# Gated-delta recurrence: the next round's front moved into the levels, and levels two to four of both directions issued together on four 64x64 quarters

**Profile.** One profiled execution on the slowest core, in us unless ns is written; L12 is line 12 of the kernel. 1 busy time (PEld: TensorE's weight loads), 2 busy tenths in 40 slices (PEclk: granted clock), 3 DMA queues, 4 the chain that ended last, 5 costly groups with the idle time before them and its releaser, 6 DMA issues.

```text
span 2283.6 us, 37010 instructions
## 1 busy us (share of the span) xinstructions
PE 2212.3 (97%) x14690; PEld 1790.0 (78%) x14690; DVE 870.6 (38%) x1533; ACT 793.4 (35%) x1256; POOL 1013.7 (44%) x469
## 2 busy tenths in 40 slices
PE   6999999989999999999999999999999999899999
PEld 5789867777678888878878888887888887658999
DVE  4566566565511311353471131133122113665212
ACT  3445444433432132232233223224222221554453
POOL 0357622343344444434434444443444444205888
PEclk9999999999999999999999999999999999999999
DMA  8335476455443333325324333322423333203666
GB/s 283 93 105 159 136 259 223 148 187 206 155 153 124 93 93 96 97 102 184 92 93 157 113 99 92 92 92 83 166 93 94 93 99 92 71 19 112 186 190 186
DMA packets 90931, 297.56 MB, mean 130 GB/s; under 512 B 8992, under 2 KB 21664, under 8 KB 90400
## 3 DMA queue, kind: packets, MB, share of 16 engines
q1 hardware_dynamic: 90640, 295.05, 40.1%
q10 hardware_dynamic: 144, 0.34, 0.1%
HBM read 294.31 MB, written 1.05 MB: 129 GB/s over the span
## 4 chain that ended last, share of the span: by engine, by line
issue 55%; POOL 23%; PE 16%; DVE 2%; DMA 1%; ACT 1%; POOLq 1%; SPq 1%; DVEq 0%; ACTq 0%
POOL w_lo L571 23%; PE bank L599 3%; PE bank L603 3%; PE bank L600 3%; PE bank L643 2%; PE bank L1614 1%; PE bank L1625 1%; DVE gdn_outer L1984 1%; PE bank L1593 1%; PE bank L1067 1%; PE bank L1530 1%; DMA first_mods<-in_modstream 0%; DVE gdn_outer L1986 0%; PE bank L1637 0%; POOLq L576 0%
## 5 line engine op out<-in xcount | busy, mean ns | idle before, releaser
L571 POOL TENSOR_TENSOR w_lo<-w_raw,w_hi 128x1024 fp32r<-128x1024 f32 x379 | 923.1, 2439 | 1091.0 <-ACT w_hi L839 1090.6
L599 PE MATMUL bank<-n_hi,w_lo 128*128 128x512 f32 (+1 forms) x2216 | 789.0, 356 | 12.7 <-POOL w_lo L571 5.7
L603 PE MATMUL bank<-n_lo,w_hi 128*128 128x512 f32 (+1 forms) x2216 | 782.5, 353 | 2.5 <-DVE n_lo L757 2.1
L600 PE MATMUL bank<-n_hi,w_hi 128*128 128x512 f32 (+1 forms) x2216 | 781.6, 353 | 0.0
L839 ACT CAST w_hi<-w_raw 128x1024 fp32r<-128x1024 f32 x383 | 402.6, 1053 | 764.2 <-PE bank L603 740.3
L599 PEld LDWEIGHTS bank<-n_hi,w_lo 128*128 128x128 f32 x2216 | 416.4, 188 | 91.4 <-issue 16.6
L603 PEld LDWEIGHTS bank<-n_lo,w_hi 128*128 128x128 f32 x2216 | 416.4, 188 | 69.7 <-DVE n_lo L757 4.1
L600 PEld LDWEIGHTS bank<-n_hi,w_hi 128*128 128x128 f32 x2216 | 416.7, 188 | 63.2
L2390 DVE TENSOR_TENSOR prod<-silu,bank 128x512 f32<-128x512 f32 (+1 forms) x88 | 54.5, 620 | 717.8 <-PE bank L603 710.6
L599 PE MATMUL bank<-g_hi,w_lo 128*128 128x512 f32 (+1 forms) x768 | 283.2, 369 | 1.7 <-DVE g_lo L2381 1.7
L603 PE MATMUL bank<-g_lo,w_hi 128*128 128x512 f32 (+1 forms) x768 | 282.9, 368 | 0.0
(11 more groups left out here) (386 smaller groups left out, 1878.7 us busy)
## 6 DMA issues: line engine op xcount, KB each, us to landing
w_raw<-in_stream SPq DMA_DIRECT2D x383, 512.0 KB, 3.6
late<-in_modstream SPq DMA_DIRECT2D x56, 512.0 KB, 4.6
mod_raw<-in_modstream SPq DMA_DIRECT2D x48, 512.0 KB, 5.9
w_raw<-in_modstream SPq DMA_DIRECT2D x48, 512.0 KB, 6.0
first_mods<-in_modstream SPq DMA_DIRECT2D x6, 1024.0 KB, 10.8
h<-in_tokens SPq DMA_DIRECT2D x2, 1024.0 KB, 6.2
first_mods<-in_modstream SPq DMA_DIRECT2D x4, 512.0 KB, 9.1
consts<-in_consts SPq DMA_DIRECT2D x1, 1152.0 KB, 5.9
```

Source lines behind the costliest of these rows:

```text
L571: nc.gpsimd.tensor_tensor(w_lo[:, slot, :], w_raw[:, slot, :], w_hi[:, slot, :].bitcast(F32), ALU.subtract).then_inc(w_lo_ready, 1)
L599: nc.tensor.matmul(out_ap, wl, hi, start=start, stop=False)
L600: nc.tensor.matmul(out_ap, wh, hi, start=False, stop=False)
L603: return nc.tensor.matmul(out_ap, wh, lo, start=False, stop=stop)
```

**Timings so far.**

| | us |
|---|---|
| runs shown, median (lowest, highest) | 2294.05 (2288.71, 2294.27) |
| profiled execution, own time | 2285.42 |
| its span on the core | 2283.6 |
| recurrence, left L1614 of r0 to the last output product | 273.44 to 527.45 |

**Computes.**

```python
def _gated_delta_rule(q, k, v, g, beta, s0):
    decay = jnp.exp(jnp.where(incl, g[..., :, None] - g[..., None, :], -jnp.inf))
    kb = k * beta
    a_mat = jnp.where(strict, jnp.einsum('bhncd,bhnsd->bhncs', kb, k) * decay, 0.0)
    rhs = jnp.concatenate([v * beta, kb * jnp.exp(g)[..., None]], axis=-1)
    sol = lax.linalg.triangular_solve(eye + a_mat, rhs, left_side=True, lower=True, unit_diagonal=True)
    qk = jnp.einsum('bhncd,bhnsd->bhncs', q, k) * decay
    ...
    def step(state, inp):
        v_new = u_i - jnp.einsum('bhcd,bhdv->bhcv', w_i, state)
        o_i = (jnp.einsum('bhcd,bhdv->bhcv', q_i, state) + jnp.einsum('bhcs,bhsv->bhcv', qk_i, v_new))
        state = state * jnp.exp(gl_i)[..., None, None] + jnp.einsum('bhcd,bhcv->bhdv', k_i, v_new)
        return state, o_i
```

**Patch.** The change rearranges the recurrence and its waits; the arithmetic is the same.

1. `left_both` and `right_both` issue levels 2 to 4 for both directions in one group. BWD's halves are crossed (`crossed`): BWD's results of `left` go to the other half of PSUM rows, so that the four products of one head lie on four different 64x64 quarters. BWD's transpose at levels 1 to 3 becomes two instructions of 64 rows, which swap the halves of `xc`.
2. `sums(r + 1)` moves in front of `keys_state`. `gram` of r1 and r5 moves behind level 3's left of r0 and r3, `gram` of r4 in front of r3's level 2. `masked_gram`, the decay and the query decay of the next round move into the present one; `decayed_blocks` is cut out of `first_blocks`. The query decay gets a second buffer.
3. `MOD_SLOTS` is two parts in each of six slots.
4. On POOL `beta_masks(r + 1)` (L1894) moves in front of `low_half` (r0) and `values`.

```diff
-    MOD_SLOTS = {"first": 2, "half": 4, "last": 2, "key": 4}
+    MOD_SLOTS = {"first": 2, "left2": 2, "right2": 2, "half": 2, "last": 2, "key": 2}
...
+        def crossed(d, i):
+            return half(1 - i) if d == BWD else half(i)
+
+        def left_both(r, li):
+            batches = per_batch(r)
+            for n, d, t, hs, b0, gc in batches:
+                if li == 2:
+                    pe.wait_ge(p_lev, nth(2, r, 0, d))
...
+                pe.wait_ge(d_xm, nth(5, r, li - 1, d))
+            for j in range(4):
+                for n, d, t, hs, b0, gc in batches:
...
+                    for i in range(2):
+                        last = nc.tensor.matmul(upper(b0 + 1, crossed(d, i))[:, j], a_li[half(i), j],
+                                                w["xtc"][half(i), j], start=True, stop=True)
+                    if j == 3:
+                        last.then_inc(g_p1, 1)
+
+        def right_both(r, li):
+            batches = per_batch(r)
+            for n, d, t, hs, b0, gc in batches:
+                pe.wait_ge(a_t1, nth(6, r, li - 1, d))
+                pe.wait_ge(d_xt, nth(5, r, li - 1, d))
...
-            for d in (FWD, BWD):
-                left(r, 2, d)
-            for d in (FWD, BWD):
-                right(r, 2, d)
-            for d in (FWD, BWD):
-                left(r, 3, d)
+            elif r == 3:
+                for d in (FWD, BWD):
+                    gram(pe, 4, d)
+            left_both(r, 2)
+            some_mods(r, "left2")
+            right_both(r, 2)
+            some_mods(r, "right2")
+            left_both(r, 3)
+            if r in (0, 3):
+                for d in (FWD, BWD):
+                    gram(pe, r // 3 * 4 + 1, d)
...
-            for d in (FWD, BWD):
-                right(r, 3, d)
-            for d in (FWD, BWD):
-                left(r, 4, d)
+            right_both(r, 3)
+            left_both(r, 4)
+            if r + 1 < len(ROUNDS):
+                for d in (FWD, BWD):
+                    sums(pe, r + 1, d)
             for d in (FWD, BWD):
                 keys_state(r, d)
-            for d in (FWD, BWD):
-                right(r, 4, d)
+            right_both(r, 4)
...
             for d in (FWD, BWD):
-                if r + 1 < len(ROUNDS):
-                    gram(pe, r + 1, d)
-                    sums(pe, r + 1, d)
                 new_values(r, d)
... (ACT, behind level 4's copies)
+            if more:
+                for d in (FWD, BWD):
+                    decay_argument(r + 1, d)
+                if ROUNDS[r + 1][0] >= 2:
+                    for d in (FWD, BWD):
+                        query_decay(r + 1, d)
+                decay(r + 1, FWD)
             for n, d, t, hs, b0, gc in batches:
                 act.wait_ge(g_p1, nth(6, r, 4, d))
                 nc.scalar.copy(W[d]["t1c"], upper(b0 + 1, width=BLK)).then_inc(a_t1, 1)
+            if more:
+                decay(r + 1, BWD)
... (POOL)
+            if r + 1 < len(ROUNDS):
+                beta_masks(r + 1)
             if r == 0:
                 low_half(pool, N_IN + 2, (N_IN + 2) % RING)
             values(r)
... (DVE)
-                    tt(w["pt"][:], w["pt"][:], kept_qk(r, d) if shared(r) else b4(b0), ALU.mult).then_inc(d_pt, 1)
+                    tt(w["pt"][:], w["pt"][:], kept_qk(r, d), ALU.mult).then_inc(d_pt, 1)
+            if more:
+                for d in (FWD, BWD):
+                    masked_gram(dve, r + 1, d)
             for d in (FWD, BWD):
                 add_level(r, 4, d)
... (DVE, behind the copies of the 32-blocks, before those to xt)
+            if more:
+                for d in (FWD, BWD):
+                    decayed_blocks(r + 1, d)
... (DVE, the end of the round)
-            if more:
-                masked_gram(dve, r + 1, FWD)
-            values_decay(r, FWD)
-            if more:
-                masked_gram(dve, r + 1, BWD)
-                first_blocks(r + 1, FWD)
-            values_decay(r, BWD)
-            if more:
-                first_blocks(r + 1, BWD)
+            for d in (FWD, BWD):
+                if more:
+                    first_blocks(r + 1, d)
+                values_decay(r, d)
```

More of the change, by code:

```diff
@@ L1627, in right @@
             last.then_inc(g_p2, 1)
+        def crossed(d, i):
[5 more added lines that the diff above has]
+                    pe.wait_ge(p_lev, nth(2, r, 0, d))
+                elif li == 3:
+                    pe.wait_ge(p_lev, nth(2, r, 1, d))
+                pe.wait_ge(d_xm, nth(5, r, li - 1, d))
+            for j in range(4):
+                for n, d, t, hs, b0, gc in batches:
+                    w = W[d]
+                    a_li = w["a2"] if li == 2 else w["al"][:, li - 3]
+                    for i in range(2):
[8 more added lines that the diff above has]
+                pe.wait_ge(d_xt, nth(5, r, li - 1, d))
+            for j in range(4):
+                for n, d, t, hs, b0, gc in batches:
+                    w = W[d]
+                    for i in range(2):
+                        last = nc.tensor.matmul(packed(b0 + 1, half(i))[:, j], w["xc"][crossed(d, i), j],
+                                                w["t1h"][crossed(d, i), j], start=True, stop=True)
+                    if j == 3:
+                        last.then_inc(g_p2, 1)
         def keys_state(r, side):
@@ L1788, in decay, with query_decay @@
             last.then_inc(a_dist, 1)
+        def decay(r, side):
+            n, d, t, hs, b0, gc = per_batch(r)[side]
+            w = W[d]
             act.wait_ge(a_dist, n + 1)
             nc.scalar.activation(w["dec"][:], w["dec"][:], ACT.Exp, scale=-1.0).then_inc(a_dec, 1)
-        def query_decay(r):
-            for n, d, t, hs, b0, gc in per_batch(r):
-                m = n - X_BATCH0
-                if m >= 2:
-                    act.wait_ge(g_o, m - 1)
-                nc.scalar.activation(W[d]["qdec"][:], b4(b0), ACT.Exp).then_inc(a_qd, 1)
+        def query_decay(r, side):
+            n, d, t, hs, b0, gc = per_batch(r)[side]
+            m = n - X_BATCH0
+            if m >= 4:
+                act.wait_ge(g_o, m - 3)
+            nc.scalar.activation(query_room(r, d)[:], b4(b0), ACT.Exp).then_inc(a_qd, 1)
         def tail_copy(r, li, side):
@@ L1823, in act_recur @@
             with_x = step_ >= 2
-            keep_gram(r, FWD)
+            if r == 0:
+                keep_gram(0, FWD)
             tail_copy(r, 1, FWD)
             mods_copied(r, "first")
-            keep_gram(r, BWD)
+            if r == 0:
+                keep_gram(0, BWD)
             tail_copy(r, 1, BWD)
@@ L1953, in flat, with decayed_blocks @@
             return ap.rearrange("p j c -> p (j c)")
-        def first_blocks(r, side):
+        def decayed_blocks(r, side):
             n, d, t, hs, b0, gc = per_batch(r)[side]
@@ L1985, in add_level @@
             dve.wait_ge(d_xm, nth(5, r, li, d))
-            nc.vector.transpose(flat(w["xc"]), flat(w["xtc"])).then_inc(d_xt, 1)
+            if d == BWD and li < 4:
+                for i in range(2):
+                    last = nc.vector.transpose(flat(w["xc"])[half(1 - i)], flat(w["xtc"])[half(i)])
+            else:
+                last = nc.vector.transpose(flat(w["xc"]), flat(w["xtc"]))
+            last.then_inc(d_xt, 1)
         def outputs(r):
@@ L2021, in dve_recur @@
         for d in (FWD, BWD):
+            decayed_blocks(0, d)
             first_blocks(0, d)
@@ L2025, in dve_recur @@
             with_x = step_ >= 2
+            more = r + 1 < len(ROUNDS)
             late = r and ROUNDS[r - 1][0] == 2
@@ L2034, in dve_recur @@
                 state_sum(r - 1, FWD)
+            turned_groups(r, "left2")
             for d in (FWD, BWD):
                 add_level(r, 2, d)
+            turned_groups(r, "right2")
             if r:
```

116 lines of the change are left out of this document (68 added, 48 removed).

**Estimate beforehand.** The prediction took the levels as latency-bound, with the two directions hiding each other, not TensorE-bound. It summed +8.8 (r0), +1.0 (clock) and +2.0 (r1 to r7) to 11.8 us, giving 2306 us on a 2294.05 median; range 2299 to 2314.

**After the run.** Slower: a run takes 0.85% more time than it did.

The changed kernel takes 2307.26 us (median of 5 runs, 2303.06 to 2311.56), the kernel before beside it 2288.71 (5 runs, 2286.04 to 2294.27): ratio 1.0085, 95% interval 1.0066 to 1.0104. It is slower by 18.6 us. The forecast was 2306. That nearness flatters the working: it forecast +11.9 us, and put that on a median of 2294.05 that further runs of the kernel before do not repeat (2288.71 here, 2286.4 to 2287.5 in the later comparisons). By the difference it was 6.7 us short.

What follows compares the result with a forecast made beforehand.

Steps and rivals of the forecast that it cites:

- The overlap of the quarters: Joined groups of levels 2 to 4: four 64x64 quarters overlap, so 32 records issue in 0.47 to 0.5 us.
- The level's period: Joined levels: both directions wait for the slower, so a level takes 3.7 us against 2.56.
- r1 to r5: Recurrence rounds r1 to r5: changes of -0.3, +1.3, +0.6, -1.3 and -1.7 us from levels, moved work and filler.
- r3's step: Round r3: as r2, Gram of r4 and r5 moved into the levels, less tail Gram and r4's starting wait: +0.6 us.
- r6 and r7: Last two recurrence rounds: r6 +1.1 us; r7, with no next round, +2.3 us.
- r0: First recurrence round: filler between levels waits for late DMA parts, +8.8 us, plus 1.0 for the lower clock.
- the second half of BWD's transpose: Joined levels: the extra instruction, at most 0.45 us, is covered by right's wait for ACT and costs nothing.
- The clock: Behind r0's idle stretch: a few products run at 1.2 GHz, costing 1.0 us (0 to 2.5).
- TensorE as the bound: Rival, levels of r1 to r7: filled gaps hide latency and overlapped issue wins, -11 or 2283 us; chance 0.14.
- r0's wait hidden: Rival, r0: its wait stays hidden or is avoided, leaving +2 to +3, 2296 us; chance 0.12.
- No overlap: Rival, joined groups: quarters do not overlap, each of six groups a round takes 0.45 more, 2327 us; chance 0.06.

Runs made afterwards that it cites:

- e3: Changed kernel with BWD's halves not crossed, so joined groups use two quarters, and BWD's transpose one instruction: +33.8 us against the kernel before.
- e10: Kernel before with levels 2 to 4 joined and an unread product of 480 columns in each otherwise empty gap: +16.1 us against the kernel before.
- e1: Changed kernel with r0's filler back in its old slots (first 2, half 4, last 2, key 4): +13.3 us against the kernel before.
- e2: Changed kernel with POOL doing `low_half` ahead of `beta_masks` in r0: +15.9 us against the kernel before.
- e6: Changed kernel with eight unread 128x128x512 products in r0's wait between filler parts 18 and 19: +14.7 us against the kernel before.
- e4: Changed kernel with levels alternating between directions, BWD's transpose one instruction, and the old filler slots: +5.0 us against the kernel before.
- e5: Kernel before with only levels 2 to 4 joined and crossed, front and filler as before: +37.1 us against the kernel before.
- e7: Changed kernel with r0 alternating, fuller filler in later rounds' level gaps, `keep_gram` (r1, r5) and `low_half`/`values` moved ahead: -3.2 us against the kernel before.
- e11: Full-fill kernel (r0 alternating, later rounds joined) plus unread products ahead of `new_values` and output products, and a DVE wait: +3.2 us against the kernel before.
- e9: Full-fill kernel's filler slots and ACT and POOL order, but every round's levels alternate and nothing is crossed: +0.3 us against the kernel before.

**Why the prediction was right or wrong.**

**The overlap of the quarters: right.** A joined group was to issue in 0.47 to 0.5 us; with its drain it takes 0.69, as 16 records did, and e3 gives 0.46 as what the crossing is worth. The Trainium skill, "TensorEngine Tiling (Array Packing)", Restrictions and Gotchas, forbids different row tiles the same PSUM bank at one time; here each direction's two halves write one bank, and the trace doesn't show them serialised.

**The level's period: right.** 3.7 predicted, 3.70 measured, in e10 3.71 with the clock at 1.00. e10's 16 us (12.7 in its rounds) are the joined levels' latency in a kernel of their own.

**r1 to r5: right but for r3.** Predicted -0.3, +1.3, +0.6, -1.3 and -1.7, measured -0.3, +1.6, +2.3, -1.0 and -1.7. (The terms given for r3 add up to 0.5.) The wait of 1.27 at r4's start is gone, as said. r3's step failed: it let `sums` follow level 4's left at once, but `sums` waits for the Gram's copies, which stand on ACT behind the copies of level 4. 1.3 us, and the same in r0. I had walked TensorE's order and not that of ACT for the moved step.

**r6 and r7: the latency too high, r7 near by luck.** r6 was to lose 1.1 and loses 0.5 where its clock is 1.00 (33.61 in e1, e2 and e6). r7 was to lose 2.3 and lost 2.1, but with its clock at 0.50 from 530.3 to 533.6: from left 4 to right 4 are 4.05 us, in e10 at 1.00 2.61. By that 1.4 us of r7 are the clock and 0.7 the change. The prediction had not counted a wait of TensorE in r7 of the kernel before, which goes:

```profile
510.80 0.97 PE L1614 MATMUL bank<-gdn_outer,gdn_dec 64*64 64x64 f32 x26 [1.61 <-issue]
```

**r0: the mechanism right, its size 3.4 short** (9.8 predicted, 13.2 measured). Kept busy (e6) r0 takes 39.5: 37.7, the 1.3 of the Gram's copy, and 0.5 that no run takes apart. The other 2.5 are the clock, which I had at 1.0. Two errors within it cancelled, which is luck. SP's issue was to move by 2.0 us and moved by 4.4, because POOL's `low_half` also stands behind L2005 of BWD, which waits for DVE (280.84 instead of 278.43). In that are the second half of BWD's transpose (0.89 against 0.45 in e4), which the prediction put at nothing, and level 1's right at the lower clock (1.12 against 0.68). But part 19 was used 3.8 us behind the issue, where it had been 6.9, so that part 21 in e6 starts 19.05 us into r0, where 18.8 was predicted. The late issue was not harmless: e2 takes 1.8 us of it away, and the use comes 1.9 earlier.

**The clock: the term that failed.** I charged 1.0 us, in r0 alone, since I looked only at the long idle stretch before 534 in the earlier trace rows. It cost 2.5 in r0, some 1.4 in r7 and 3.3 in r6, where TensorE had no long wait: the levels of r6, groups of 0.69 us with waits of 0.38, 0.93 and 1.37 between them, came before it, and the clock stood at 0.50 from 503.2 to 513.0, through `new_values`, which waits for nothing and took 3.75 us (2.02 in r2). e5 and e10 show the size it can have: 21 us. The Trainium skill, "TensorE: Matmul & The Clock Gate", A second HAM failure mode: psum-queue depth-cycling, says that frequent short idle times between groups of matmuls can make the clock go back and forth; e5's 0.77 in r1 against e10's 1.00 agrees. I had weighed a rule for PSUM and not this one.

**The sum.** Of the 8.1 us that the recurrence is over its forecast, the clock is 6.2 (2.5 + 3.3 + 1.4 - 1.0) and the Gram's copy 2.6; the rest is 0.7 under. By the medians the miss is 6.7; the base of 2294.05 was 5.3 too high and hid most of it.

**The rivals.** TensorE as the bound (2283): not in the change as made, with a period of 3.70. But its own condition, that the filler fills the gaps, is what e7 does, and there the recurrence is 7.8 us under before and the whole 3.2. r0's wait hidden: no, 7.66 us in the trace. No overlap: no, by e3.

**Open:** why the clock falls in one round or execution and not in another with the same instructions (the start of r0 in six kernels of ten, r6 after, r2 in e6), and why e7's runs spread to 0.989. In e11, with more gaps filled, it still fell in r5.

**What to carry to other kernels.**

Joining two chains that hid each other's waits halves the issue time and exposes the waits: do it only together with other work that is put into the new gaps, and compare it with a kernel whose gaps are filled and whose chains still alternate (e7 and e9: 7.3 us in five rounds, 3.6 by the medians). Price a gap twice, once for the wait and once for the clock in everything that follows it; a few products whose result nobody reads tell the two apart in one run. When a step is moved on one engine, walk the queue of each engine that feeds it, and put the difference, not the sum, beside the measurement.

**What the runs showed of the hardware.**

Four 64x64 quarters of TensorE run fully beside each other: 32 records in 0.69 us against 1.15 when two groups share quarters (e3), although two of them write the same bank, in different halves of its rows.

The granted clock fell to 0.50 behind levels whose longest waits were 1.37 (r6 after) and 1.38 us (r1 of e5): not a stall as in r0, but short bursts and short waits in turn. At the start of r0 it fell behind groups of 0.68 us with waits of 0.39 to 0.66 between them, in six kernels, and behind the same groups and waits it stood at 1.00 in four others: a profile at 1.00 does not say that the next one will be. Products whose result nobody reads were free in such waits and gave back more than they took: eight in a stall of 7.7 us 2.5 us, five in the gaps of r1's levels 5.2 (36.66 in e5, 31.48 in e10). In e11 they gave nothing back: its median is 3.2 us over the kernel before, e7's 3.2 under.
